# A decoder layer on eight cores: other tables for who subtracts which weight tile, and when

## What was changed

Only the tables differ. GpSimd still subtracts 17 tiles. Among tiles 4 to 29 (the mixer and the output projection) VectorE now makes 5, 6, 14, 19, 20, 22, 25 and 27, and GpSimd 7, 15 and 26 in their place; among the 22 tiles of UP (30 to 51) GpSimd makes 31, 33, 40, 44, 48 and 50, where it made 30 alone. In VectorE's walk tile 4 comes after `gate_parts` and not ahead of it, tile 5 (of KM) after the first of the four parts of the gate rows, and tile 6 (of O) after the last; before, tile 7 came there, and GpSimd made 5 and 6. At the last residual items VectorE had tile 31 before ("mrgT", 1), 32 and 33 before ("OUT", 0, 1), 34 before ("x2T", 0) and 35 before ("x2T", 1); now it has 29 before ("mrgT", 1), 30 before ("OUT", 1, 0), none before ("OUT", 0, 1), and 32 before ("x2T", 1). Tile 26's upper half and, on VectorE, its lower half stood before ("probT", 7) and ("pv", 7); now its upper half is made before ("pv", 7), and the lower half on GpSimd.

```diff
-BY_POOL = [5, 6, 8, 9, 10, 11, 12, 13, 14, 16, 19, 20, 22, 25, 27, 28, 30]
+BY_POOL = [7, 8, 9, 10, 11, 12, 13, 15, 16, 26, 28, 31, 33, 40, 44, 48, 50]
 BY_VECTOR = [n for n in range(SPLIT) if n not in BY_POOL]


-UPPER_AT = [8, 13, 18, 18, 18, 19, 20, 27, 27, 27, 36, 45, 45, 46, 53, 53, 58, 58, 64, 64, 72, 72, 81, 85, 89,
-            89, 89, 92, 92, 95, 95, 97, 97, 98, 103, 103, 103, 106, 106, 110, 110, 114, 114, 118, 120, 120,
-            123, 124]
-LOWER_AT = [1, 14, 16, 20, 22, 23, 24, 31, 33, 37, 39, 47, 49, 50, 57, 58, 63, 68, 69, 76, 76, 77, 88, 89, 92,
-            92, 94, 96, 98, 98, 99, 101, 104, 104, 109, 109, 112, 112, 113, 114, 117, 117, 118, 121, 125, 125,
-            125, 129]
+UPPER_AT = [7, 11, 17, 17, 18, 20, 26, 35, 40, 40, 40, 44, 44, 44, 50, 50, 56, 59, 64, 64, 70, 70, 84, 88, 88,
+            92, 93, 93, 94, 96, 96, 100, 101, 101, 102, 102, 103, 105, 105, 105, 110, 110, 110, 115, 117, 121,
+            121, 130]
+LOWER_AT = [12, 14, 17, 27, 31, 36, 36, 36, 42, 43, 45, 51, 54, 54, 57, 60, 67, 67, 70, 76, 81, 90, 93, 93, 94,
+            96, 97, 99, 101, 104, 104, 104, 105, 107, 107, 107, 107, 111, 111, 116, 120, 120, 120, 123, 126,
+            127, 135, 136]
```

## The program it belongs to

```python
h = rms_norm(x, norm_mix_g)
proj = h @ w_in            # q,k,v of attention; q,k,v,o of the mLSTM; i,f gates; two branch gates
y_attn  = merge_heads(moba_attention(rope(q_a), rope(k_a), v_a)) @ w_branch_attn
q_m, k_m = silu(causal_dwconv([q_m, k_m], conv_mlstm))
hm = rms_norm(mlstm_chunkwise(q_m, k_m, v_m, i_m + i_bias, f_m + f_bias), mlstm_norm_g)
y_mlstm = (merge_heads(hm) * sigmoid(o_m)) @ w_branch_mlstm
x = x + (sigmoid(g_a) * y_attn + sigmoid(g_m) * y_mlstm) @ w_out
u = causal_dwconv(rms_norm(x, norm_ffn_g) @ w_up, conv_ffn)     # width 3
gate, up = split(u)
x = x + (silu(gate) * up) @ w_down
return rms_norm(x, norm_final_g)
```

## The kernel as it stood

| | before |
|---|---|
| time, median of 3 runs | 309.75 us (307.61 to 310.01) |
| profiled execution, its own time | 310.73 us |
| its span (slowest core) | 309.2 us (cores 300.9 to 309.2) |
| TensorE busy | 272.5 us, 88% |
| VectorE busy | 207.6 us, 67% |
| ScalarE busy | 183.2 us, 59% |
| GpSimd busy | 99.8 us, 32% |
| DMA | 72.29 MB, mean 234 GB/s |

### One profiled run, no edit

One profiled execution on the slowest core, in us unless ns is written; L12 is line 12 of the kernel. 1 busy time (PEld: TensorE's weight loads), 2 busy tenths in 40 slices (PEclk: granted clock), 3 DMA queues, 4 the chain that ended last, 5 costly groups with the idle time before them and its releaser, 6 DMA issues.

```text
span 309.2 us, 4506 instructions; the slowest of 8 cores (300.9 to 309.2 us)
## 1 busy us (share of the span) xinstructions
PE 272.5 (88%) x1323; PEld 181.5 (59%) x1323; DVE 207.6 (67%) x356; ACT 183.2 (59%) x265; POOL 99.8 (32%) x52
## 2 busy tenths in 40 slices
PE   4594987999759989999999979977989999999990
PEld 4481765687448868778655665644546666654320
DVE  0557658899883577166667754896489998966513
ACT  0633499622728676133779776672798955663413
POOL 1000004666571973206069758950000000000003
PEclk9999799999959999999999999995999999999997
DMA  5999943247910302088299999998899999999301
GB/s 73 297 333 282 360 156 103 121 144 263 344 64 2 136 12 124 3 329 353 94 324 289 320 393 339 280 338 296 263 336 329 357 322 344 342 348 379 126 0 34
DMA packets 11446, 72.29 MB, mean 234 GB/s; under 512 B 1557, under 2 KB 1813, under 8 KB 3231
## 3 DMA queue, kind: packets, MB, share of 16 engines
q1 hardware_dynamic: 10991, 71.86, 69.2%
q10 hardware_dynamic: 432, 0.15, 0.3%
HBM read 71.48 MB, written 0.26 MB: 232 GB/s over the span
## 4 chain that ended last, share of the span: by engine, by line
PE 42%; DVE 24%; issue 11%; ACT 10%; DMA 7%; SPq 4%; POOLq 1%; DVEq 0%; ACTq 0%; POOL 0%
DVE w_lo L518 9%; DMA x_own<-x_own 7%; PE ps L1552 6%; PE ps L1328 6%; PE ps L1323 6%; PE ps L1324 6%; PE ps L1298 4%; PE ps L1299 4%; PE ps L1300 4%; ACT w_hi L623 3%; DVE cv L1246 3%; DVE cacc L1047 2%; SPq L537 2%; PE ps L1335 2%; ACT ps L702 1%
## 5 line engine op out<-in xcount | busy, mean ns | idle before, releaser
L623 ACT ACTIVATE w_hi<-w_slot 128x2048 fp32r<-128x2048 f32 x51 | 96.6, 1917 | 31.5 <-PE ps L1300 13.4
L597 POOL TENSOR_TENSOR w_lo<-w_slot,w_hi 128x1024 fp32r<-128x1024 f32 x34 | 91.3, 2713 | 63.6 <-ACT w_hi L623 63.6
L518 DVE TENSOR_TENSOR w_lo<-w_slot,w_hi 128x2048 fp32r<-128x2048 f32 x34 | 82.9, 2459 | 17.1 <-ACT w_hi L623 16.0
L1323 PE MATMUL ps<-w_hi,h_hi 128*66 128x512 f32 x136 | 54.5, 401 | 1.5 <-ACT u_sb L807 1.5
L1324 PE MATMUL ps<-w_lo,h_hi 128*66 128x512 f32 x136 | 54.1, 397 | 0.0
L1328 PE MATMUL ps<-w_hi,h_lo 128*66 128x512 f32 x136 | 37.0, 394 | 0.0
L605 POOL TENSOR_TENSOR lo_sb<-x,gF 64x512 f32<-64x512 f32 x2 | 2.8, 1420 | 97.1 <-DVE x L1270 97.1
L1298 PE MATMUL ps<-hT_hi,w_hi 128*128 128x512 f32 x64 | 26.4, 412 | 1.4 <-ACT vm L674 1.4
L1323 PEld LDWEIGHTS ps<-w_hi,h_hi 128*66 128x66 f32 x136 | 18.8, 139 | 14.5 <-issue 3.7
L1299 PE MATMUL ps<-hT_lo,w_hi 128*128 128x512 f32 x64 | 26.1, 408 | 0.0
L1300 PE MATMUL ps<-hT_hi,w_lo 128*128 128x512 f32 x64 | 26.0, 406 | 0.0
(11 more groups left out here) (259 smaller groups left out, 395.6 us busy)
## 6 DMA issues: line engine op xcount, KB each, us to landing
w_slot<-w SPq DMA_DIRECT2D x62, 1024.0 KB, 9.8
xt<-x_tok SPq DMA_DIRECT2D x1, 2048.0 KB, 22.0
x_win<-xT SPq DMA_DIRECT2D x4, 256.0 KB, 8.8
w_slot<-w SPq DMA_DIRECT2D x4, 256.0 KB, 9.1
x_win<-xT SPq DMA_DIRECT2D x1, 1024.0 KB, 11.7
x_own<-x_own SPq DMA_DIRECT2D x1, 264.0 KB
x<-x_own SPq DMA_DIRECT2D x1, 264.0 KB
gF<-g_final SPq DMA_DIRECT2D x1, 256.0 KB, 8.4
```

The lines of the kernel that those rows point to most:

```text
L518: eng.tensor_tensor(lo(n), raw(n), hi(n).bitcast(F32), ALU.subtract).then_inc(done, 1)
L597: ins = pool.tensor_tensor(lo(n)[:, cols], raw(n)[:, cols], hi(n)[:, cols].bitcast(F32), ALU.subtract)
L623: act.activation(hi(n), raw(n), ACT.Copy).then_inc(hi_ready, 1)
L1323: pe.matmul(dst, hi(k), wh[:, k, :], start=first and k == 0, stop=False)
```

## On the chip

The edit saved 3.9% of the run time.

| | before | after |
|---|---|---|
| time, median of 4 runs | 309.88 us | 296.85 us (296.14 to 298.48) |
| ratio | | 0.961, 95% interval 0.9535 to 0.9685 |
| span by core, profiled execution | 300.9 to 309.2 us | 286.2 to 294.6 us |
| TensorE busy (slowest core) | 272.5 us, 88% | 271.1 us, 92% |
| VectorE busy | 207.6 us | 204.1 us |

What follows compares the result with a forecast made beforehand. The prediction took TensorE to bound the kernel over long stretches, with time to gain only where it idles. Gains of about 3.5, 6 (3 wait, 3 slow clock) and 1 us, summed to 10.5, less 2.25, gave 301.5 us, range 296.5 to 307.5.

Steps and rivals of the forecast that it cites:

- GpSimd beside the gate rows costs VectorE 4.5 us: Gate rows: without a GpSimd subtraction beside them L965 and L975 lose 4.0 us, and smaller operations give 0.5.
- About 3.5 us come of it, as a shorter wait for the sigmoid input: At 83 to 88 us: after the tile exchanges, net about 3.5 us earlier, shortening TensorE's 5.0 us wait.
- The x2 add waits behind one subtraction, and without it there 6 us go: Residual add x2: with no subtraction ahead of it, about 3 us of wait and 3 us of slow clock go.
- Moving tiles of UP to GpSimd brings almost nothing there: UP, 240 to 260 us: TensorE is busy nine tenths or more, so moving VectorE's tiles to GpSimd gains almost nothing.
- Tile 26 out of the way of the attention output gives 1 us: Last attention reads: moving tile 26 out of their way gives about 1 us more.
- 10.5 us in sum, 2.25 us off for new waits and slow clock: Whole kernel: gains sum to 10.5 us, less 2.25 us for new waits and slow clock that stays.
- The way to the other side: UP: GpSimd's tiles late or stretching VectorE's; TensorE waits about 0.4 us in ten rounds, 314 us; over 1% slower 0.10.

## Afterwards

### Why the direction was right and several terms were not

The prediction was 301.5 us (296.5 to 307.5), a gain of 8.25 us; measured were 296.85 us and a gain of 13.0 us, by the ratio 0.961 (0.9535 to 0.9685). The cause stated outright: the tables shorten TensorE's waits, they save no work (TensorE is busy 271.1 us, 272.5 before). Three to somewhat over four tenths of the gain comes from the early part, above all from VectorE's gate rows (a chain of small operations on 4 partitions for the gates of the mLSTM), which no longer run beside GpSimd's subtractions. The rest comes from the attention output and the residual add x2, where VectorE and ScalarE have fewer weight tiles to do ahead of what TensorE waits for. With the new tables for tiles 4 to 10 alone the kernel took 305.14 us, with those for tiles 11 to 51 alone 301.76, and the kernel before took 309.19 beside them. In what follows, a time of TensorE between two of its instructions is the median over the eight cores unless it is called a mean.

1. *GpSimd beside the gate rows costs VectorE 4.5 us.* Right in kind, too small. On the slowest core the rows took 15.5 us before and 8.9 us after, 6.6 us less: the prediction counted two full-width operations (4x512, 2.70 and 2.67 us instead of 0.68) and 0.5 us for the rest, and missed the scans (four of 4x128 took 3.52 us before, one of them 2.54; four take 1.36 after). The 2.67 us were seen on two cores only; on the other six a second scan of 4x128 took 2.6 us in its place. That GpSimd can do this, whatever the order of VectorE's tiles, was shown by adding six GpSimd subtractions beside these rows in the changed kernel: they took 22.5 us, and the kernel 309.71 (some 7 us of it a wait for a tile that only the new table puts behind the rows). On two cores of after GpSimd's first tile still meets the last row operation (4x66, 2.44 us instead of 0.22), and the wait behind is 3.5 us there and not 0.6 to 1.0.

2. *About 3.5 us come of it, as a shorter wait for the sigmoid input.* TensorE's wait for it was 5.0 to 5.9 us on all cores before and is 0.6 to 1.0 us on six of them after. TensorE gained 7.3 us from the rstd matmuls to the cos transposes: 1.5 up to the gates matmul, 4.9 from there to the wait, 0.9 behind it. Most of the 4.9 are the 6.6 us of the rows less the 2.3 us of tile 5, which VectorE now makes among them: from its first reading of the gates to the end of the rows VectorE took 12.7 us instead of 17.2 on the slowest cores. The 1.5 are read from the rows and not tested: five cores of before waited 1.2 to 1.8 us for `gate_parts`, which stood behind tile 4, and none of after did. The 0.9 are clock, for which the prediction had no term here: behind the wait TensorE's granted clock fell on all cores of before, and stayed up on three of after, where this stretch took 9.2 us and not 10.4 to 11.5.

3. *The x2 add waits behind one subtraction, and without it there 6 us go.* The size of the term was near (from the at_tok transposes to the last x2 transpose TensorE took 24.1 us instead of 29.6), the reason given was not enough. Moving two subtractions of the old tables from before the add to behind it made the kernel slower, 312.6 us: the first x2 transposes came 3.2 us sooner, but the next item that TensorE needs then stood behind three subtractions, and it waited 5.6 us there. In the changed kernel VectorE has four tiles in its walk from ("BM", 1) to the second x2 transposes instead of six, and GpSimd makes two of the UP tiles that follow. With those two given back to VectorE, one of them at this place, the time of TensorE from the first x2 transposes to the first uT transposes was 23.6 us instead of 19.5, and the kernel took 298.77 us. So the tiles that GpSimd took over count here; how much of the gain is the number of VectorE's tiles and how much their places is open.

4. *Moving tiles of UP to GpSimd brings almost nothing there.* The length of the part says so: from TensorE's first uT transposes to its first DN matmul 47.4 us before and 47.6 after. As a statement on the tiles it is wrong: with four of the six given back to VectorE the part took 54.9 us, 7.3 more. VectorE enters UP with tiles that it put off at the x2 add, and it was busy for 19.15 of the 20 us from 240 to 260 us before; GpSimd's help pays for the putting off, and is booked at another place than the gain.

5. *Tile 26 out of the way of the attention output gives 1 us.* From the first pv matmul to the at_tok transposes TensorE took 13.2 us instead of 16.2, 3.0 less. Putting tile 26's rounding back ahead of the last head's probabilities, and one subtraction of VectorE ahead of the output, cost 1.3 us; the other 1.7 were read from the rows and not tested. TensorE waited about 1.8 us for `probT` and 0.6 us for `at_tok` here before, and for neither after.

6. *10.5 us in sum, 2.25 us off for new waits and slow clock.* The slow clock behind the x2 wait went with it. New waits came, but on some cores alone: the UP part took 51.0 and 49.3 us on two of eight cores, and a weight tile that landed late stands in the chain of one of them. By means over the cores the spans fell by 14.7 us: 6.4 in the early part, where the prediction had 3.5; 3.0 at the attention output, where it had 1; 5.9 from there to UP, where it had 6; 0.4 between; and 1.0 was lost in UP and at the start. So the sum was low by the scans, the place of tile 4, the first slow clock and the attention output, and 2.25 us off was more than the new waits took.

7. *The way to the other side, GpSimd's tiles in UP arriving late or stretching VectorE's (314 us).* The stretching came, the waits did not. A tile took GpSimd up to 8.2 us there (4.7 to 4.8 earlier in the kernel, where VectorE works on PSUM), and of VectorE's 15 subtractions between the first x2 transposes and DN two took 4.5 and 2.7 us instead of 2.3; TensorE did not wait for one of GpSimd's tiles.

The Trainium skill, page "SBUF — State Buffer", section "SBUF: two separate sides", states that VectorE and GpSimd arbitrate for a shared port pair with an exclusive lock, held for the whole instruction, and that a VectorE operation with two SBUF inputs takes part in it against a GpSimd operation that reads SBUF. The trace of before agrees: the two full-width operations of 2.70 and 2.67 us ended at 59.90 and 67.93 us, each 0.54 us after a subtraction of GpSimd had ended (59.36 and 67.39), whenever they had started; and a VectorE multiplication of 128x512 that reads PSUM took 0.68 us beside a running GpSimd in the trace of after. The Trainium skill, page "SBUF — State Buffer", section "Who interferes with whom", states that a VectorE instruction with two SBUF inputs contends with a GpSimd instruction that reads SBUF; by that rule the scans contend as well, and the trace agrees: one of 4x128 took 2.54 us.

The Trainium skill, page "Perfetto Trace Analysis", section "Optimizing Scalar/DVE Operations", warns that offloading from VectorE to GpSimd might not help because of that port. The run on UP decides otherwise for this kernel: with four tiles less on GpSimd the part was 7.3 us longer.

### What to carry to other kernels

Short operations on SBUF data in a critical chain are where a neighbour on GpSimd costs most: each can stand until the neighbour's instruction ends, so keep GpSimd off during that chain and give it work when VectorE reads PSUM. A wait behind a background task in a walk was removed here by having fewer such tasks up to there, and not by moving two of them one item further, and the engine that takes over the put-off work later earns its gain at another place. A background task that other engines need, put right behind a critical chain, carries a delay of the chain to TensorE by a second way: with GpSimd beside the rows in the changed kernel TensorE waited 7.1 us for such a tile and then 5.6 us for the chain's own result. Compare two traces by stretches between the same instructions of the engine whose order did not change, on all cores: from the attention output to UP the stretches of the changed kernel agree within 0.2 us from core to core, where the times of its runs scatter by 2.3 us, while the early ones scatter by 2 to 3 us themselves and have to be read core by core.

### What the runs showed of the hardware

- A VectorE operation of 4x128 or even 4x1 elements can stand about as long as one of 4x512 when GpSimd runs: in the kernel with the added subtractions two additions of 4x1 took 2.20 us instead of 0.40, and three `tensor_scalar` of 4x128 took 4.73 instead of 0.67, beside GpSimd instructions of 128x1024; the operation of 4x512 there took 2.64.
- In that kernel 9.58 us of extra GpSimd work cost about 12 us (median span 290.9 to 302.8), since the stretched chain ran into the next GpSimd work and a weight tile waited behind the chain.
- After a wait of TensorE of 3.4 us (the kernel before) or 5.6 us (two subtractions moved behind the x2 add) the matmuls ran at 0.43 us and not 0.23 for some 6 and 3.6 us, the lower of the two clock levels (1.2 instead of 2.4 GHz); after the wait of 0.2 us in the changed kernel the clock stayed.
- From 155 to 280 us DMA is busy for eight tenths or more in every slice of the kernel before, and for nine tenths or more in after. In three of the eight kernels (the changed one, the one with its tables for tiles 11 to 51 alone, and the one with the added subtractions) one or two of eight cores had a UP part of 49.3 to 52.5 us instead of 47.6 (TensorE was some 4 to 15 us earlier there than in the kernel before); two others, 5 and 13 us earlier, had none, nor had the kernel before (47.4 on all its cores). That the late weight tile is the cause was read from the chain of one core and not tested.
